# First adaptive products with the columns of c stationary and TensorE two chunks ahead

### What is the reference?

```python
shift, scale, gate = jnp.split(jax.nn.silu(c) @ w_ada + b_ada, 3, axis=-1)   # w_ada: 1024 x 3072
h = rmsnorm(x, g_norm) * (1 + scale[:, None]) + shift[:, None]
z = h @ w_in
# ... attention, sparse attention, gates, output projection
return x + gate[:, None] * (m @ w_out)
```

### Which lines change?

The two columns of silu(c) become the stationary operand and the tile moves, 128 columns at a time, so the result is 2 x 128 in one PSUM row pair; ScalarE copies it to SBUF and TensorE transposes it back to 128 x 2. TensorE takes the tiles of chunk k+2 and turns those of chunk k+1 ahead of the products of chunk k. VectorE's share is the shifts of chunks 1, 3, 5 and 7 instead of 3 to 7, and its sum of a chunk no longer waits for TensorE's tiles of that chunk. silu(c) in rows is loaded and computed before x is, and the first two tiles are loaded ahead of x; tile 0 and 8 are computed ahead of the squares. Some buffers move. Left out below are the lines that lower one count from 112 to 96.

```diff
--- before.py
+++ after.py
@@ -71,7 +71,7 @@
 EARLY_GB = 2
 FIRST_DSA = 2 + NH * NQ
 ADA_STEP = 34
-FIRST_ON_DVE = (3, 4, 5, 6, 7)
+FIRST_ON_DVE = (1, 3, 5, 7)
 
 RING = 3
 SLOT = 1024
@@ -348,7 +348,10 @@
         s_tht = sem("c_by_rows_tanh")
         s_tanh = sem("c_tanh")
         s_silt = sem("c_by_rows_silu")
-        s_pada = sem("first_ada_on_tensor")
+        s_id = sem("ident_loaded")
+        s_pada = sem("first_ada_rows")
+        s_prow = sem("first_ada_rows_copied")
+        s_ptrn = sem("first_ada_turned")
         s_sq = sem("first_squared")
         s_st = sem("first_summed")
         s_rt = sem("first_root")
@@ -437,17 +440,19 @@
         s_y = sem("final_ready")
         s_yo = sem("final_stored")
 
-        ada_at = [buf.rearrange("p a t -> p (a t)")[:, o:o + D] for buf, n in ((bias_p, 4), (gate_a, 2), (qb, 2))
+        ada_at = [buf.rearrange("p a t -> p (a t)")[:, o:o + D] for buf, n in ((bias_p, 4), (gate_a, 2), (gate_b, 2), (qb, 2))
                   for o in range(0, n * D, D)]
-        ada_at += [wide[:, o:o + D] for o in range(4352, 4352 + 6 * D, D)] + [shared[:, o:o + D] for o in (0, D)]
+        ada_at += [wide[:, o:o + D] for o in range(4352, 4352 + 6 * D, D)]
         summed = shared[:, 2 * D:3 * D]
-        th = gate_b.rearrange("p a t -> p (a t)")[:, 0:2 * D].rearrange("p (a k) -> p a k", a=2)
+        th = [buf.rearrange("p a t -> p (a t)")[:, 0:D] for buf in (ckv, bias_s)]
+        ada_rows = kb_s[0:2, 0:4 * P].rearrange("p (a c) -> p a c", a=2)
         onehot = probs[0:NBK, 0:2, :].rearrange("p a t -> p (a t)")[:, 0:ND]
         masks_f = pT[:, 1, 0:3 * P].rearrange("p (a c) -> p a c", a=3)
         repeat_f = pT[0:TS, 1, 3 * P:4 * P]
         bias_rows = qb[0:NH, :, :].rearrange("p a t -> p (a t)")[:, 0:ND]
-        first_on_pe = [t for t in range(16) if t not in FIRST_ON_DVE]
-        ada_sum = {t: turned[:, t % 2, 2 * i:2 * i + 2] for i, t in enumerate(first_on_pe)}
+        first_on_pe = [[t for t in (k, KD + k) if t not in FIRST_ON_DVE] for k in range(KD)]
+        ada_sum = {t: (po, ps[:, 1, :])[k % 2][:, 4 * k + 2 * j:4 * k + 2 * j + 2]
+                   for k in range(KD) for j, t in enumerate(first_on_pe[k])}
 
         isteps = [(i, h) for i in (1, 2, 3, 4) for h in range(NH)]
 
@@ -539,24 +544,24 @@
                                  A["wts"][tile[0], o:o + p * width].rearrange("(p w) -> p w", p=p)).then_inc(s_w[n % RING], 16)
 
                 sp.dma_start(silu_t[:, :, :], A["cT"]).then_inc(s_ct, 16)
+                sp.dma_start(ident[:, :], A["ident"]).then_inc(s_id, 16)
                 sp.dma_start(ones[:, :], A["ones"]).then_inc(s_ones, 16)
-                for g in range(2):
-                    sp.dma_start(xT[:, 4 * g:4 * g + 4, :], A["xT"][:, 4 * g:4 * g + 4, :]).then_inc(s_x[g], 16)
-                for dst, src in ((b_ada, A["b_ada"]), (g_x, A["g_x"])):
-                    sp.dma_start(dst[:, :], src[DEPTH - 1]).then_inc(s_vec, 16)
-                load((0, "kx", 0), P, 1024)
+                sp.dma_start(silu_c[:, :, :], bass.AP(tensor=A["c"].tensor, offset=0, ap=[[0, P], [D, 2], [1, D]])).then_inc(s_c, 16)
                 for k in range(KD):
                     for t in (k, KD + k):
                         o = offs["ada", t]
                         sp.dma_start(ada_at[t], A["wts"][0, o:o + P * D].rearrange("(p k) -> p k", p=P)).then_inc(s_first[k], 16)
                     if k == 0:
-                        sp.dma_start(silu_c[:, :, :], bass.AP(tensor=A["c"].tensor, offset=0, ap=[[0, P], [D, 2], [1, D]])
-                                     ).then_inc(s_c, 16)
-                    if k == 1:
+                        for g in range(2):
+                            sp.dma_start(xT[:, 4 * g:4 * g + 4, :], A["xT"][:, 4 * g:4 * g + 4, :]).then_inc(s_x[g], 16)
+                        for dst, src in ((b_ada, A["b_ada"]), (g_x, A["g_x"])):
+                            sp.dma_start(dst[:, :], src[DEPTH - 1]).then_inc(s_vec, 16)
+                        load((0, "kx", 0), P, 1024)
+                    if k == 2:
                         load((0, "qi", 0), P, 1024)
                 for dst, src in ((relb[:, :], A["relb"]), (onehot, A["onehot"])):
                     sp.dma_start(dst, src).then_inc(s_bias_in, 16)
-                for dst, src in ((masks_f, A["masks"]), (repeat_f, A["repeat"]), (ident[:, :], A["ident"]), (swap[:, :], A["swap"]),
+                for dst, src in ((masks_f, A["masks"]), (repeat_f, A["repeat"]), (swap[:, :], A["swap"]),
                                  (rope_cos[:, :], A["cos"]), (rope_sin[:, :], A["sin"]), (g_fin[:, :], A["g_fin"])):
                     sp.dma_start(dst, src).then_inc(s_const, 16)
 
@@ -622,25 +627,36 @@
 
             @block.tensor
             def _(pe):
+                def first_ada(k):
+
+                    pe.wait_ge(s_first[k], 32)
+                    if k >= 2:
+                        pe.wait_ge(s_prow, k - 1)
+                    for j, t in enumerate(first_on_pe[k]):
+                        wt = ada_at[t].rearrange("p (k c) -> p k c", k=KD)
+                        for c in range(KD):
+                            last = pe.matmul(turned[0:2, k % 2, P * j:P * j + P], silu_t[:, c, :], wt[:, c, :],
+                                             start=(c == 0), stop=(c == KD - 1))
+                    last.then_inc(s_pada, 1)
+
+                def first_turn(k):
+
+                    pe.wait_ge(s_prow, k + 1)
+                    for j, t in enumerate(first_on_pe[k]):
+                        last = pe.transpose(ada_sum[t], ada_rows[:, k % 2, P * j:P * j + P], ident[0:2, 0:2])
+                    last.then_inc(s_ptrn, 1)
+
+                pe.wait_ge(s_silt, 1)
+                first_ada(0)
+                pe.wait_ge(s_ones, 16)
                 for k in range(KD):
                     pe.wait_ge(s_sq, k + 1)
-                    if k == 0:
-                        pe.wait_ge(s_ones, 16)
                     for b in range(2):
                         last = pe.matmul(ps[:, b, 0:HF], ones[:, :], squares[:, k % 3, half(b)],
                                          start=(k == 0), stop=(k == KD - 1))
                     last.then_inc(s_st, 1)
-                pe.wait_ge(s_silt, 1)
-
-                def first_ada(k):
-
-                    pe.wait_ge(s_first[k], 32)
-                    for t in (k, KD + k):
-                        if t in ada_sum:
-                            wt = ada_at[t].rearrange("p (k c) -> p k c", k=KD)
-                            for c in range(KD):
-                                last = pe.matmul(ada_sum[t], wt[:, c, :], silu_t[:, c, :], start=(c == 0), stop=(c == KD - 1))
-                    last.then_inc(s_pada, 1)
+                pe.wait_ge(s_id, 16)
+                pe.wait_ge(s_rt, 1)
 
                 for layer in range(DEPTH):
                     def at(s, count):
@@ -700,11 +716,13 @@
                                 last.then_inc(s_full if n < 3 else s_q01, 1)
 
                     if layer == 0:
-                        first_ada(0)
                         first_ada(1)
+                        first_turn(0)
                         for step in range(KD + QI_LAG):
-                            if 0 < step < KD - 1:
-                                first_ada(step + 1)
+                            if step + 2 < KD:
+                                first_ada(step + 2)
+                            if step + 1 < KD:
+                                first_turn(step + 1)
                             if step < KD:
                                 pe.wait_ge(s_hp if step % 2 else s_he, step // 2 + 1)
                                 if step == 0:
@@ -1008,6 +1026,19 @@
             def _(act):
                 act.wait_ge(s_ct, 16)
                 act.activation(tanh_t[:, :, :], silu_t[:, :, :], ACT.Tanh, scale=0.5).then_inc(s_tht, 1)
+                act.wait_ge(s_c, 16)
+                for g in range(2):
+                    act.activation(th[g], silu_c[:, g, :], ACT.Tanh, scale=0.5).then_inc(s_tanh, 1)
+
+                def first_rows(k):
+
+                    act.wait_ge(s_pada, k + 1)
+                    if k >= 2:
+                        act.wait_ge(s_ptrn, k - 1)
+                    n = P * len(first_on_pe[k])
+                    act.activation(ada_rows[:, k % 2, 0:n], turned[0:2, k % 2, 0:n], ACT.Copy).then_inc(s_prow, 1)
+
+                first_rows(0)
                 for k in range(KD):
                     if k % 4 == 0:
                         act.wait_ge(s_x[k // 4], 16)
@@ -1018,9 +1049,6 @@
                 act.wait_ge(s_eps, 1)
                 act.activation(rstd[0].rearrange("p (b t) -> p b t", b=2), ps[:, :, 0:HF], ACT.Sqrt,
                                bias=eps[:, :], scale=1.0 / D).then_inc(s_rt, 1)
-                act.wait_ge(s_c, 16)
-                for g in range(2):
-                    act.activation(th[:, g, :], silu_c[:, g, :], ACT.Tanh, scale=0.5).then_inc(s_tanh, 1)
 
                 prepared = [0]
 
@@ -1042,6 +1070,8 @@
 
```

(16 more changed lines are left out.)

### What did one profiled run look like?

The page is one execution under the profiler, slowest core; times in us unless marked ns, Lnnn a source line. Parts: engine busy times, 40 slices in busy tenths (PEclk is TensorE's granted clock), DMA queues, the critical chain, the costliest instruction groups (busy, mean ns, idle before and its releaser), DMA issues.

```text
span 1259.5 us, 19928 instructions
## 1 busy us (share of the span) xinstructions
PE 1163.2 (92%) x7756; PEld 1026.4 (81%) x7756; DVE 710.3 (56%) x1577; ACT 476.1 (38%) x1077; POOL 345.6 (27%) x210
## 2 busy tenths in 40 slices
PE   6789999999999999989978899999999999998995
PEld 5778698577888888879977789777888888887995
DVE  3443899672348775164675489965144832226566
ACT  5123435542443333332344543633244333333232
POOL 1123165121112322233333245502112222223331
PEclk8569799999999999989989879998899999999998
DMA  9305232121114444113443112221111421121342
GB/s 368 120 21 158 74 99 70 55 68 34 34 34 151 151 152 151 66 37 118 164 148 103 64 30 88 63 71 40 34 35 35 151 87 53 52 63 47 107 157 72
DMA packets 36670, 114.17 MB, mean 91 GB/s; under 512 B 5592, under 2 KB 8248, under 8 KB 35680
## 3 DMA queue, kind: packets, MB, share of 16 engines
q1 hardware_dynamic: 35264, 110.38, 26.4%
q10 hardware_dynamic: 1312, 2.51, 0.6%
HBM read 105.75 MB, written 7.12 MB: 90 GB/s over the span
## 4 chain that ended last, share of the span: by engine, by line
PE 84%; DVE 9%; ACT 3%; issue 2%; POOL 1%; DMA 0%; POOLq 0%; DVEq 0%; SPq 0%; ACTq 0%
PE pj L665 18%; PE pj L667 17%; PE pj L666 17%; PE po L961 6%; PE ps L905 4%; PE turned L933 3%; PE ps L896 2%; PE turned L642 2%; PE pj L850 2%; PE ps L908 1%; PE pj L824 1%; PE po L950 1%; PE pj L835 1%; PE ps L778 1%; PE turned L778 1%
## 5 line engine op out<-in xcount | busy, mean ns | idle before, releaser
L665 PE MATMUL pj<-h_hi,w_hi 128*128 128x272 f32 x1776 | 533.8, 301 | 39.3 <-DVE h_lo L1395 18.3
L667 PE MATMUL pj<-h_lo,w_hi 128*128 128x272 f32 x1776 | 522.9, 294 | 0.0
L666 PE MATMUL pj<-h_hi,w_lo 128*128 128x272 f32 x1776 | 520.2, 293 | 0.0
L1794 POOL TENSOR_TENSOR w_lo<-ring,w_hi 128x1024 fp32r<-128x1024 f32 x112 | 272.9, 2437 | 613.3 <-ACT w_hi L1041 613.2
L665 PEld LDWEIGHTS pj<-h_hi,w_hi 128*128 128x128 f32 x1776 | 344.9, 194 | 44.4 <-DVE h_lo L1395 18.6
L666 PEld LDWEIGHTS pj<-h_hi,w_lo 128*128 128x128 f32 x1776 | 345.1, 194 | 0.3
L667 PEld LDWEIGHTS pj<-h_lo,w_hi 128*128 128x128 f32 x1776 | 343.5, 193 | 0.0
L1041 ACT ACTIVATE w_hi<-ring 128x1024 fp32r<-128x1024 f32 x112 | 119.1, 1063 | 142.2 <-PE pj L667 128.9
L1226 ACT ACTIVATE probs<-logit,negmax 128x128 f32<-128x128 f32 (+2 forms) x68 | 39.2, 577 | 200.3 <-DVE negmax L1552 186.3
L1552 DVE CUSTOM_DVE_ANT_0 logit<-ps,bias_p 128x128 f32<-128x128 f32 (+1 forms) x64 | 31.5, 492 | 146.6 <-PE ps L908 146.5
L1543 DVE TENSOR_REDUCE negmax<-ps 128x1 f32<-128x128 f32 (+1 forms) x64 | 31.4, 490 | 113.4 <-PE ps L898 113.2
(11 more groups left out here) (241 smaller groups left out, 1488.1 us busy)
## 6 DMA issues: line engine op xcount, KB each, us to landing
ring<-in_wts SPq DMA_DIRECT2D x150, 512.0 KB, 3.6
wide<-in_xT SPq DMA_DIRECT2D x4, 1088.0 KB, 5.7
wide<-in_wts SPq DMA_DIRECT2D x6, 512.0 KB, 15.2
ring<-in_wts SPq DMA_DIRECT2D x6, 384.0 KB, 3.0
x_between<-wide ACTq DMA_DIRECT2D x8, 272.0 KB, 2.1
wide<-x_between SPq DMA_DIRECT2D x2, 1088.0 KB, 5.6
bias_p<-in_wts SPq DMA_DIRECT2D x4, 512.0 KB, 12.5
bias_p<-bias_rows SPq DMA_DIRECT2D x1, 2048.0 KB, 8.0
```

The costliest lines, as they stand in the source:

```text
L665: pe.matmul(out, hi, h_hi[:, k, half(b)], start=(k == first), stop=False)
L666: pe.matmul(out, lo, h_hi[:, k, half(b)], start=False, stop=False)
L667: return pe.matmul(out, hi, h_lo[:, k, half(b)], start=False, stop=(k == stop))
L1794: pool.tensor_tensor(w_lo[:, slot, :], w(splits[n]), w_hi[:, slot, :].bitcast(F32), ALU.subtract).then_inc(s_wlo, 1)
```

### What were the times without the change?

| what | value |
|---|---|
| median of three runs | 1254.35 us (1250.44 to 1255.29) |
| the profiled execution, its own time | 1261.31 us |
| its span in the profile | 1259.5 us |
| PE busy, share of the span | 1163.2 us, 92% |
| DVE busy | 710.3 us, 56% |
| ACT busy | 476.1 us, 38% |
| PE in the span's chain that ended last | 84% |
| granted TensorE clock, mean | 0.93 |
| L642, tiles of w_ada on PE, first 125 us | 176 instructions, 34.2 us busy |
| L630, sums of squares, 272 columns f32 | 32 instructions, 9.0 us busy, at clock 1.00 |
| L770, 64x256 f32 into ps | 8 instructions, 1.6 us busy |
| DVE reciprocal L1384 | at 17.60, 3.55 us |
| DVE silu(c) product L1387 | 2 instructions, 2.24 us each |
| wait of DVE for PE L642, first 100 us | 18.7 us in 5 waits (L1406), 8.4 us in one (L1408) |
| wait of PE for DVE h_lo, first 100 us | 18.3 us in 4 waits |

### What was expected?

TensorE and VectorE were taken to wait for each other at half clock; three pairs save 13 us and last products 2, a 3.5 us later start costs, net 11 to 12, giving 1242 us, range 1233 to 1252.

### Did it help?

About level: a run takes 0.4% less time than it did.

The changed kernel took 1249.43 us, the median of 20 executions (1243.03 to 1254.27), against 1254.62 us before, the median of 20 (1249.46 to 1260.38). The ratio is 0.996 with a 95% interval of 0.9944 to 0.9976: a gain of 5.2 us or 0.4%, where 12 us had been forecast. The profiled execution took 1243.03 us with a span of 1240.9 us; the profiled one of before took 1261.31 us. The pair of traces differs by 18 us and the medians by 5, so the traces can't simply be subtracted.

What follows compares the result with a forecast made beforehand.

Steps and rivals of the forecast that it cites:

- a pair of chunks takes 17.45 us: First stage of the kernel before: h_lo at 62.90 to h_lo at 80.35 us, clock a half from 22 to 84.
- three pairs: Chunk pairs of the first stage, each 13 us instead of 17.45: saves about 13 us.
- last products: Products at the end of the first stage, run at full clock: 2 us more saved.
- start: Before the first h_lo: x lands later and chunk 1 needs a 2.6 us sum, so h_lo comes about 3.5 us later.
- stage: Net of pairs, last products and start: 11 to 12 us saved, nearly all on the path.
- The changed pair: Two chunks after the change: 11.5 us chain, taken as 13 us because some half clock stays.
- the chain of a pair at full clock: Products, tiles, turning, then VectorE's modulation, scaling and h_lo: 11.5 us, with VectorE's 2.6 us sum hidden in it.
- the surcharge for a falling clock: TensorE idles about 2.6 us per pair, so some half clock stays: 13 us taken instead of 11.5.
- the slower side that the prediction had named: Clock stays at half: pair chain 19.7 us, later start, kernel about 1264 us; slower given 0.08.

Runs made afterwards that it cites:

- the second comparison: The changed kernel run again unedited against 26 executions of the kernel before on one chip: 1247.60 us, median of 10, against 1251.37 us, ratio 0.9964.

### Why the prediction had the direction and missed the size

**The outcome.** By the traces of ordinary executions the change makes the first stage about 6 us shorter, because TensorE now streams 128 columns of each w_ada tile past two stationary columns, in place of loading the tile as weights for two moving columns, and so keeps its full clock for most of the stage: the half clock on record in it adds up to 10 and 14 us in the two traces of the changed kernel, and to 65, 48 and 48 us in the three of the kernel before. The direction, the mechanism and the range held; the size did not. 12 us had been forecast, 5.2 us were measured (ratio 0.996, interval 0.9944 to 0.9976).

**The step that failed: "a pair of chunks takes 17.45 us", with the clock at a half from 22 to 84 us.** Both were read from the one trace of the kernel before and taken for the kernel. That execution took 1261.3 us, 7 us above the median of its kernel, which stood in the table beside it. In two further traces of the same kernel, of ordinary executions (1252.15 and 1255.19 us), the clock came back to 0.78 and to 1.00 inside the stage and the later pairs took 14.0 to 14.6 us. The end of the stage, marked by the four small products behind its last projection, came at 83.5 and 83.4 us instead of 88.8, and in the changed kernel at 77.4 and 78.2 us. So the gain in the stage is 5.7 us (83.5 less 77.8), and 5.3 of the 12 us forecast were never there to be won. The 5.7 us lie close to the 5.2 us between the medians, but they are means of two traces each, and the two of the changed kernel come from shorter executions than its median. In the second comparison, all on one chip, the medians differed by 3.8 us (1251.4 and 1247.6).

**The terms of the forecast, each against the traces.** h_lo is VectorE's low part of a chunk, which releases the chunk's products; three pairs of chunks lie between the first and the last of the even ones. Gains in us:

| term | forecast | the first traces of the two kernels | two other traces of before against both of the changed kernel |
|---|---|---|---|
| three pairs | 13 | 16.8 | 12.0 |
| last products, from the last h_lo to the end mark | 2 | 0.7 | -0.6 |
| start, up to the first h_lo | -3.5 | -6.1 | -5.7 |
| stage | 11.5 | 11.4 | 5.7 |

That the changed stage ended nearly where the forecast put it, at 77.4 us for 88.8 less 12, is luck: it did more in the pairs and less in the two other terms than had been forecast. Against the ordinary executions two errors meet in the pairs: three of them took 46.7 us in the kernel before and not 52.4 (three times 17.45), and 34.7 us in the changed one and not 39, which leaves 12.0. Of the 5.8 us that the stage lacks there, 1.0 are missing in the pairs, 2.6 in the last products and 2.2 at the start.

**The changed pair: 13 us forecast, 11.9, 11.1 and 11.9 us measured.** A second trace has 11.6, 12.6 and 10.3 us, and the mean of the six is 11.6. With idle time of TensorE filled by products that nobody reads, the clock stayed at 1.00 and the pairs took 10.4, 11.1 and 10.3 us, where the chain of a pair at full clock had been put at 11.5. So both the chain (by 0.9 us) and the surcharge for a falling clock (1.0 us for 1.5) had been put too high. But the dips are real: with the gaps so filled, the stage ended at 73.0 us and the median was 7.8 us lower than the changed kernel's on the same chip.

**The last products: 2 us less forecast, between 0.7 us less and 0.6 us more measured.** They took 8.4 us before, 7.8 us in the two other traces of before, and 7.7 and 9.1 us in the changed kernel, where a dip of the clock falls on them (from 70.1 to 73.5 us, and from 69.1 to 75.9 us).

**The start: first h_lo 3.5 us later forecast, 5.5 to 6.1 us measured** (34.5 and 34.8 against 28.7 to 29.0). Not only did x land later: TensorE did the first two tiles ahead of the squares at half its later pace (9.8 to 16.2 us), and ScalarE waited to copy their rows before it squared x, so the squares began at 16.5 us where 12 had been estimated. Putting the squares first again brought the reciprocal 2.2 us earlier and the kernel nothing (1248.2 against 1247.6 us), since VectorE's scaling then ran beside a GpSimd split and took 2.72 us instead of 0.75.

**A tile costs nearly the same on TensorE either way; the clock decides.** From the start of one tile to the start of the next it took, as weights, 3.3 us at half clock (31.17 to 34.44 us) and 1.7 us at the full one (16.65 to 18.35 us), both in the kernel before; as moving columns 1.75 us at the full clock (41.30 to 43.05 us) and 3.4 us at the slow pace of the first instructions (9.79 to 13.15 us). With the tiles put back as weights, so that the copies and turns of their sums fell away and the rest of the change stayed, the clock was 0.50 from 36 to 78 us, the stage ended at 90.6 us and the kernel took 1260.8 us, 13.2 us more than with it and 9.4 us more than before. That is near the slower side that the prediction had named, 1264 us with the clock at half, though the pairs took 15.7, 17.0 and 12.8 us and not 19.7. In the kernel before the clock fell at 21 to 22 us in all three traces, with TensorE busy all the time, since about 17 us on weight loads and two-column products, and from 22 to 26 us it stayed at 0.50 with TensorE busy without a break; so busy time alone doesn't tell it here. Whether the narrow products or the wide loads do it, no run separates. The Trainium skill, "TensorE: Matmul & The Clock Gate", section "What's actually happening", calls the throttled clock the default that activity releases. For the gaps the traces agree with that rule: filled with products, they no longer cost the full clock.

**What stays open.** All kernels spread over 9 to 17 us from one execution to the next, and the spread goes with the mean clock (the changed kernel: span 1240.9 us at 0.960, 1252 us at 0.948). Part of it arises behind the stage: two traces of the kernel before end the stage within 0.1 us and differ by 3.1 us in span, with the clock at 0.93 against 0.80 from 836 to 862 us. In the first trace of the kernel before the clock was 0.50 from 134 to 140 us and in the two others 1.00; in the second trace of the changed kernel it was 0.50 from 124 to 134 us and in the first 1.00. Part of it arises in the stage, which ended 5.3 us later in the third. How it divides in the long executions of the changed kernel was not traced.

### What carries over to other kernels?

A trace is one execution: before its numbers go into a sum, compare its own time and mean clock with the median, and where the stage's price hangs on the clock, read the stage in more than one trace. Check each term of a sum by itself: an end that comes out right can hide three sizes that were wrong. In this kernel the clock fell although TensorE was busy, where its products moved two columns and loaded 128 as weights; in such a place try the operands swapped so that the wide one moves, even where the busy time stays the same. A gap of some microseconds in a stage that is bound by hand-overs can be worth filling with idle products: here 50 of them took 7.8 us off the median (4.4 to 5.2 us off the stage in single traces), and the change itself 3.8 us on the same chip.

### What did the runs show of the hardware?

The granted clock reads 1.00 from the first microsecond, but the first instructions don't run at it. In the changed kernel the first two tiles took 3.36 and 3.1 us (from 9.79 and from 13.15), and the same 16 instructions 1.75 us later at the same reading; in its second trace the change of pace came earlier, 3.37 us and then 2.4. The first record of the clock in these traces lies at 15.5 and at 14.5 us, and it is the rise to 1.00: the reading ahead of it stands for no record, not for a measured clock. Read the pace from durations there. The Trainium skill, "TensorE: Matmul & The Clock Gate", section "What's actually happening", has the throttled clock as the default; the durations and these first records agree.

VectorE's product of two SBUF operands stood still while GpSimd worked on SBUF: with the squares ahead of the first tiles, a scaling took 2.72 us instead of 0.75, beside a split of 2.34 us that had started 0.16 us earlier. In the kernel before, the two products of silu(c) took 1.23 and 3.25 us, not 2.24 us each: the first had started ahead of a split, the second ran into it; in the changed kernel, with no split beside them, both took 1.23 us. VectorE's reciprocal, which has one operand, took 3.55 us with and without a split beside it. The Trainium skill, "SBUF — State Buffer", section "SBUF: two separate sides", tells of a port pair that VectorE and GpSimd hold exclusively for a whole instruction; these durations agree.
